# Conv tap diagonals and doubled conv histories on Pool instead of VectorE in a hybrid decoder layer

### What is the reference?

```python
q, k, v, a, b = jnp.split(z, ...)            # z = rms_norm(h) @ w_in
u = a * jax.nn.sigmoid(b)                    # GLU
u_hist = jnp.concatenate([state_conv, u])    # 30 earlier rows, then the new ones
y = conv_general_dilated(u_hist, w_dw, ...)  # causal, depthwise, 31 taps, 1024 channels
y = silu(layer_norm(y + b_dw))               # then its rows of w_out
```

### What was edited?

Both operations move from VectorE's program to Pool's, with the same operands. Pool runs them per chunk behind the history transfer; the new semaphore `s_hs` tells VectorE and SyncE that a chunk's histories are doubled. The waits of the diagonal move with it, and stand in Pool's program ahead of the weight transfers that follow chunks 2, 4 and 7.

```diff
         def dve_u(e, c, tg):
             if tg == 2:
-                e.wait_ge(d_hist[c % 2], 16 * (c // 2 + 1))
-                hv = Hview(ut)[:, :, 0:30]
-                e.tensor_scalar(hv, hv, 2.0, None, op0=ALU.mult)
+                e.wait_ge(s_hs, c + 1)
...
-                if what == "d":
-                    dve_diag(e, c)
-                elif what == "v":
+                if what == "v":
...
+        def pool_diag(e, c):
+            if c == 0:
+                e.wait_ge(d_convp, 16)
+                e.wait_ge(d_convw, 16)
+                e.wait_ge(s_pat, 2)
+                e.wait_ge(s_tr, 40)
+            if c >= 2:
+                e.wait_ge(s_cm, 3 * (c - 1))
+            e.tensor_tensor(out=diag[c % 2][:], in0=pat[:].unsqueeze(1).to_broadcast([128, 32, 32]),
+                            in1=convw[:, c, :].unsqueeze(2).to_broadcast([128, 32, 32]),
+                            op=ALU.mult).then_inc(s_diag, 1)
+
+        def pool_hist2(e, c):
+            hv = Hview(UT[c % 2])[:, :, 0:30]
+            e.wait_ge(d_hist[c % 2], 16 * (c // 2 + 1))
+            e.tensor_scalar(hv, hv, 2.0, None, op0=ALU.mult).then_inc(s_hs, 1)
...
             pool_load_w(e, 3)
             pool_load_w(e, 4)
-            for c in range(2, 8):
-                pool_hist(e, c)
+            for c in range(8):
+                if c >= 2:
+                    pool_hist(e, c)
+                pool_hist2(e, c)
+                pool_diag(e, c)
                 if c in (2, 4):
                     pool_load_w(e, 5 + (c - 2) // 2)
             for t in range(7, len(wtiles)):
...
         def sp_shift(e, c):
             e.wait_ge(s_u, 3 * c + 3)
+            e.wait_ge(s_hs, c + 1)
             if c >= 1:
                 e.wait_ge(s_cm, 3 * c)
```

More of the change, by code:

```diff
@@ L202, in build_nc @@
         d_hist = [sem("d_hist%d" % i) for i in range(2)]
+        s_hs = sem("s_hs")
         d_m = sem("d_m")
@@ L954, in dve_consts @@
                 e.tensor_copy(gbc[:, q * 512:(q + 1) * 512], PB[q][:]).then_inc(s_gc, 1)
[L956 to L967, removed]
         def dve_u(e, c, tg):
```

### What did one profiled run look like?

The page is one execution under the profiler, slowest core; times in us unless marked ns, Lnnn a source line. Parts: engine busy times, 40 slices in busy tenths (PEclk is TensorE's granted clock), DMA queues, the critical chain, the costliest instruction groups (busy, mean ns, idle before and its releaser), DMA issues.

```text
span 1544.5 us, 24767 instructions; the slowest of 8 cores (1534.5 to 1544.5 us)
## 1 busy us (share of the span) xinstructions
PE 1489.7 (96%) x9180; PEld 784.5 (51%) x9180; DVE 548.4 (36%) x1134; ACT 328.9 (21%) x751; POOL 94.5 (6%) x94
## 2 busy tenths in 40 slices
PE   6999989898999899999999999999999999999997
PEld 3544545554444466644456654446664445665443
DVE  5622677675574722221122221122222112222116
ACT  4623222221544521100011110001110001111222
POOL 0100000000000000000000000000000000000360
PEclk9999999999999999999999999999999999999999
DMA  9896475565845246537533453346433543364336
GB/s 300 170 130 65 82 107 101 99 118 132 261 86 87 33 71 132 106 55 145 84 56 55 74 91 55 55 63 93 64 55 62 92 65 56 57 93 71 55 55 245
DMA packets 112293, 149.61 MB, mean 97 GB/s; under 512 B 4273, under 2 KB 92081, under 8 KB 109777
## 3 DMA queue, kind: packets, MB, share of 16 engines
q0 software_dynamic: 92432, 91.85, 41.0%
q1 hardware_dynamic: 19474, 55.65, 11.5%
q10 hardware_dynamic: 272, 0.52, 0.1%
HBM read 215.61 MB, written 15.99 MB: 150 GB/s over the span
## 4 chain that ended last, share of the span: by engine, by line
PE 90%; DVE 3%; DMA 3%; issue 2%; SPq 2%; ACT 1%; DVEq 0%; ACTq 0%
PE pb L617 32%; PE pb L634 32%; PE pb L600 7%; PE pb L390 6%; PE pb L432 4%; PE pb L444 4%; DMA xs<-xin 2%; SPq L1323 1%; DMA MT<-UT 1%; PE pb L470 1%; PE pb L373 1%; PE sc L373 0%; PE sc L470 0%; PE pb L508 0%; PE sc L488 0%
## 5 line engine op out<-in xcount | busy, mean ns | idle before, releaser
L617 PE MATMUL pb<-xT,W 128*128 128x384 bf16 x3072 | 500.2, 326 | 0.2 <-issue 0.2
L634 PE MATMUL pb<-W,AT 128*128 128x512 bf16 x2304 | 497.9, 379 | 0.0
L617 PEld LDWEIGHTS pb<-xT,W 128*128 128x128 bf16 x3072 | 300.4, 98 | 198.9 <-issue 0.4
L634 PEld LDWEIGHTS pb<-W,AT 128*128 128x128 bf16 x2304 | 225.4, 98 | 271.4
L859 ACT ACTIVATE rtmp<-pb 128x384 f32<-128x384 f32 x192 | 94.5, 492 | 774.4 <-PE pb L617 774.4
L1227 DVE TENSOR_TENSOR AT<-rtmp 128x384 bf16<-128x384 f32 x192 | 107.2, 558 | 391.5 <-ACT rtmp L859 391.5
L1238 DVE TENSOR_TENSOR h<-h,pb 128x512 f32<-128x512 f32 x144 | 99.0, 688 | 379.0 <-PE pb L634 379.0
L390 PE MATMUL pb<-W,xT 128*128 128x512 bf16 x416 | 95.7, 384 | 0.0
L432 PE MATMUL pb<-xT,W 128*128 128x384 bf16 (+1 forms) x384 | 73.1, 347 | 0.9 <-ACT QT L742 0.9
L700 ACT ACTIVATE sqscr<-h 128x512 bf16<-128x512 f32 x72 | 45.5, 632 | 120.1 <-DVE h L1238 89.1
L444 PE MATMUL pb<-xT,W 128*128 128x384 bf16 (+1 forms) x384 | 68.2, 331 | 0.0
(11 more groups left out here) (147 smaller groups left out, 829.8 us busy)
## 6 DMA issues: line engine op xcount, KB each, us to landing
W<-w_up POOLq DMA_DIRECT2D x16, 2048.0 KB, 17.5
W<-w_down POOLq DMA_DIRECT2D x16, 2048.0 KB, 15.6
MT<-UT SPq DMA_DIRECT2D x128, 104.0 KB, 2.6
xs<-xin SPq DMA_DIRECT2D x10, 1024.0 KB, 9.5
W<-w_in POOLq DMA_DIRECT2D x8, 1024.0 KB, 20.1
W<-w_out POOLq DMA_DIRECT2D x4, 2048.0 KB, 16.4
y<-h SPq DMA_DIRECT2D x8, 1024.0 KB, 4.5
h<-xin SPq DMA_DIRECT2D x3, 2304.0 KB, 16.0
```

The costliest lines, as they stand in the source:

```text
L617: ins = e.matmul(PB[n % 4][:, 0:384], W[tile % 2][:, kc, fc * 128:(fc + 1) * 128], xT2[:, kc, tg * 384:(tg + 1) * 384], start=(kc == 0), s ...
L634: ins = e.matmul(PB[6 + k][:], AT[:, c, (b - 1) * 128:b * 128], W[tile % 2][:, c, :], start=(c == 0), stop=(c == 15))
```

### What were the times without the change?

| | before |
|---|---|
| median of three runs | 1542.04 us |
| the profiled execution's own time; its span | 1546.14 us; 1544.5 us |
| TensorE busy, share of the span | 1489.7 us, 96% |
| VectorE busy; Pool busy | 548.4 us, 36%; 94.5 us, 6% |
| chain that ended last: TensorE; VectorE; DMA | 90%; 3%; 3% |
| diagonals on VectorE | 8 of 1217 ns, 142.1 to 348.4 us |
| doublings on VectorE | 8 of 276 ns, 166.4 to 365.4 us |
| w_out transfer behind chunk 7's history issued | 327.8 us |

### What was expected?

The prediction took the chain of waits to run through TensorE's gate and value products, with TensorE busy about 27 of some 29 us per chunk. It summed 1542.0 - 0.5 + 2.0 + 0.5 = 1544.0 us, range 1540 to 1547.5.

### What happened to the run time?

The kernel needs nearly the same time, 0.46% more.

The changed kernel takes 1549.59 us (median of six runs) against 1542.25 us before; the ratio is 1.0046, 95% interval 1.0033 to 1.0059, so it is slower by 5 to 9 us. In some executions one die runs at a lower clock, whatever the kernel; ratios leave them out, and so do all medians from here on: 1549.45 us after, 1542.04 us before.

A forecast was written before the change was run, and what follows sets the result against it.

The forecast's parts named there:

- the order on Pool: Pool's in-order program: weight transfers behind chunks 2, 4 and 7 wait behind a diagonal, each starting about 3 us after a shift.
- The relief of VectorE: Conv chunks, 140 to 395 us: 12 us of work leaves VectorE, hardly any on the path; credited 0.5 us.
- The shift beside w_out: Load behind chunk 7 moves from 327.8 to about 347 us, onto the shift begun at 343.38 us: 2.0 us lost.
- The two w_in transfers: Loads behind chunks 2 and 4: collided with shifts already, lose perhaps 0.5 us more.
- The rival of 1548 us: All three shifts end behind the whole weight transfer, 2 us more each: 1548 us; chance of slower overall 0.30.

### Why was the prediction wrong?

The prediction said 1544.0 us, no change; the kernel took 1549.6 us, slower by 0.46%. It named the right cause, the order on Pool, but priced it as a wait of one core, and the sizes of its terms were too small.

**Main cause.** Pool issues the weight transfers in program order, and the diagonals, which wait for a conv, now stand ahead of three of them. These transfers then run on top of the conv's own shift transfers. With the arithmetic left on Pool and the three transfers issued ahead of it, the kernel took 1543.45 us, against 1541.95 us before: the order makes about 5.9 of the 7.4 us. The w_out transfer costs most: made late alone in the kernel before, with nothing else moved, it gave 1548.04 us, and put back alone in the changed kernel it took the time from 1549.45 to 1546.27 us.

**The relief of VectorE: right.** The prediction credited 0.5 us for 12 us of work taken off VectorE. TensorE's waits for VectorE's conv evictions went from 8.8 to 8.5 us. No run shows a gain: with the order of transfers restored the kernel was 1.5 us slower than before, not told from zero by its interval (ratio 0.9999 to 1.0022).

**The shift beside w_out: right in time, wrong in price.** The prediction let this shift, the set of 16 transfers that a conv waits for, take 19.4 us beside the late w_out transfer, and so it did, from 343.39 to 362.77 us on the slowest core. That it fits to a tenth is luck: the 19.4 us came from another shift and another load, and in that execution the conv waited 0 to 3.5 us on the eight cores. Their mean, 1.9 us, is close to the 2.0 us predicted. Single shift transfers landed in 7.0 us instead of 2.3 us. The Trainium skill, DMA: Bandwidth & Descriptors, section "Issuing engines are not separate DMA queues", says that transfers from different engines' queues run on the same 16 DMA engines and interleave; the trace agrees with these two landing times. The step that failed is the price, "2.0 us lost", which counted the wait alone. With w_out alone late, the eight cores waited 0.9 to 3.9 us, 2.2 us on the mean, and the loss was 6.1 us. Two things were left out:

- TensorE's clock falls behind the wait. In the changed kernel the conv that had waited took 3.47 us, the next one of its size 1.87 us, so 1.6 us more. With w_out alone late, a core that idled 3.9 us ran the next 8 us at a granted clock of 0.67, partly at 1.2 GHz, and one that idled 0.9 us kept 1.00, all 2.4 GHz. The Trainium skill, TensorE: Matmul & The Clock Gate, section "HAM oscillation", tells of a clock that drops after waits for DMA; these two cores agree. Other cores show that the length of the wait does not settle it alone: in that execution the conv's first group of matmuls took 3.3 to 3.6 us after waits of 2.0, 2.5, 3.0 and 3.9 us, and 1.91 us after 0.9, 1.6, 1.8 and also 2.3 us.
- The metric is the slowest core, and the collision is uneven. In that same execution the core that waited 0.9 us ended at 1536.8 us and the one that waited 3.9 us at 1545.9 us. From 350 to 420 us their granted clocks averaged 0.95 and 0.90, an estimated 3.5 us of the 9.1 us between them, beside 3.0 us of wait. Over the runs with w_out late the mean core lost 3.2 us (1537.8 to 1540.9 us), the slowest 6.1 us.

**The two w_in transfers: the second mis-sized term.** The prediction said that they "collided already" and would lose 0.5 us. Late alone in the kernel before they cost 3.9 us (ratio 1.0036, 1.0009 to 1.0063); in the changed kernel, putting them back as well as w_out brought 1546.27 to 1543.45 us. That they collided heavily before was read from one execution 4 us above its kernel's median, in which the conv of chunk 3 waited 2.1 us on the slowest core and 1.2 us on the mean of the eight, as much as in the changed kernel (1.2 us). With w_out alone late, where the order was still that of the kernel before at this point, no core waited over 0.5 us for it, though the single transfers of that shift landed in a median of 6.8 to 7.1 us on all eight cores: the load and the shift did overlap before, but in that execution the conv hardly felt it. What made the difference between these two executions is not shown. Of the two transfers only the second shows a wait: no trace has one of the conv of chunk 1, beside whose shift the first transfer runs. With both late in the kernel before, the three slowest cores differ from the fastest by more than the wait: their granted clock was 0.98 instead of 1.00 from 270 to 350 us and 0.90 to 0.95 instead of 0.98 from 350 to 420 us.

**The rival of 1548 us** named the right cause, shifts held by all three transfers, though as waits of 2 us more each rather than by clock and spread.

The parts do not add: w_out, w_in and the arithmetic alone cost 6.1, 3.9 and 1.5 us, together more than the 7.4 us measured. How they share the loss in the changed kernel, whether the arithmetic on Pool costs anything, and why one core's clock falls after a wait that leaves another's alone, stays open.

### What carries over to other kernels?

An engine that issues transfers in program order is not free because its busy share is small: an operation with a wait, put ahead of a transfer, moves that transfer to where the wait ends, and that event may release another transfer that TensorE needs. Look at what else the same semaphore releases, and put the transfer first and the arithmetic behind it. A TensorE wait of a few us on one core should be priced with the slower matmuls behind it, and for the slowest core rather than the mean one.

### What did the runs show of the hardware beyond what was expected?

- The doubling of 128x480 bf16 took 1413 ns on Pool and 276 ns on VectorE, 5.1 times as long, while the diagonal of 128x1024 took 1910 against 1217 ns, 1.6 times. The Trainium skill, GPSIMD Engine Reference, section "Performance versus the Vector engine", gives 1.96 times for an f32 tensor_tensor add; the diagonal is below that and the doubling far above.
- SyncE's issue of a shift transfer took 0.6 us in the median, but in the shift of chunk 6 one of the 16 took longer on every core: 1.05 to 2.20 us before, 1.43 to 2.33 us in the changed kernel, 1.37 to 2.19 us with w_out alone late. So it is not tied to the late w_out transfer.
